# Spreading the expert weight casts, and moving two weight loads earlier, in a two-layer hybrid backbone

**Profile.** How to read it: one execution, slowest core, us unless ns; L and a number is a source line. 1 busy time by engine, 2 the same in 40 slices (tenths; PEclk the granted TensorE clock), 3 DMA queues, 4 the chain that set the end, 5 groups by cost and what they waited for, 6 DMA issues and landing times.

```text
span 3941.5 us, 58926 instructions; the slowest of 8 cores (3886.9 to 3941.5 us)
## 1 busy us (share of the span) xinstructions
PE 3315.7 (84%) x20417; PEld 1907.2 (48%) x20731; DVE 1626.7 (41%) x3064; ACT 1438.6 (36%) x2214; POOL 450.8 (11%) x458
## 2 busy tenths in 40 slices
PE   3788888883489999777888887089999999999998
PEld 3244333331145554223333333067777777777776
DVE  1443777764144444534677765112222222222222
ACT  2544587881331111454388873011111111111111
POOL 0000101011000000000200013321111111111111
PEclk9889999996799999888999998589999999999999
DMA  8124498999967652701399999835344445445211
GB/s 196 22 39 81 53 110 97 106 105 122 211 83 95 115 81 48 93 3 43 47 109 111 107 113 170 206 132 198 91 146 146 148 141 157 142 136 164 62 28 23
DMA packets 215888, 421.80 MB, mean 107 GB/s; under 512 B 31952, under 2 KB 152272, under 8 KB 207312
## 3 DMA queue, kind: packets, MB, share of 16 engines
q0 software_dynamic: 186432, 347.15, 53.4%
q1 hardware_dynamic: 29168, 70.85, 6.0%
HBM read 833.76 MB, written 192.73 MB: 260 GB/s over the span
## 4 chain that ended last, share of the span: by engine, by line
PE 68%; DVE 9%; ACT 8%; issue 8%; DMA 4%; another core or an unknown queue 2%; POOL 1%; DVEq 0%; ACTq 0%; SPq 0%; POOLq 0%
PE psall L244 67%; ACT pt L271 2%; DVE rec L309 2%; DMA out<-xrow 2%; DMA xin<-x 2%; ACT L271 1%; DVE xT L298 1%; DVE tmp L298 1%; DVE oe L305 1%; DVE t L298 1%; POOL hs L338 1%; ACT sq L271 1%; ACT hb L271 1%; DVE kf L305 1%
## 5 line engine op out<-in xcount | busy, mean ns | idle before, releaser
L244 PE MATMUL psall<-hTt,wb 128*128 128x256 bf16 x8096 | 908.9, 273 | 6.3 <-ACT hTt L271 6.3
L244 PEld LDWEIGHTS psall<-hTt,wb 128*128 128x128 bf16 x8096 | 791.9, 98 | 126.6 <-issue 9.7
L271 ACT ACTIVATE pt<-psall,rk 128x1024 bf16<-128x1024 f32 (+1 forms) x592 | 619.2, 1092 | 123.4 <-PE psall L244 122.0
L275 DVE TENSOR_TENSOR aT<-sg,psall 128x256 bf16<-128x256 f32 x506 | 213.2, 421 | 1017.0 <-PE psall L244 1010.2
L271 ACT ACTIVATE sg<-psall 128x256 f32<-128x256 f32 (+1 forms) x524 | 204.8, 391 | 1022.9 <-PE psall L244 1003.8
L244 PE MATMUL psall<-hT,wr 128*128 128x512 bf16 (+1 forms) x1722 | 349.3, 360 | 104.5 <-DMA wr<-ffn_w_down 97.3
L244 PE MATMUL psall<-wb,aT 128*128 128x512 bf16 x1887 | 429.8, 379 | 7.2
L244 PE MATMUL psall<-pt,va 128*128 128x512 bf16 (+1 forms) x1096 | 343.6, 386 | 54.8 <-DVE oe L305 48.1
L244 PE MATMUL psall<-qf,kf 96*128 96x512 bf16 x1168 | 356.7, 386 | 20.4 <-ACT pt L271 13.7
L244 PEld LDWEIGHTS psall<-hT,wr 128*128 128x128 bf16 x1760 | 172.5, 98 | 274.4 <-issue 110.4
L244 PEld LDWEIGHTS psall<-wb,aT 128*128 128x128 bf16 x2024 | 198.0, 98 | 209.6
(11 more groups left out here) (230 smaller groups left out, 2982.2 us busy)
## 6 DMA issues: line engine op xcount, KB each, us to landing
wsc<-moe_w_gate POOLq DMA_DIRECT2D x40, 1024.0 KB, 70.9
wsc<-moe_w_up POOLq DMA_DIRECT2D x40, 1024.0 KB, 79.0
wsc<-moe_w_down POOLq DMA_DIRECT2D x40, 1024.0 KB, 88.9
wb<-wsc SPq DMA_DIRECT2D x5, 3072.0 KB, 21.1
adab<-ada_w POOLq DMA_DIRECT2D x8, 1536.0 KB, 13.7
hs<-zt SPq DMA_DIRECT2D x23, 520.0 KB, 25.5
hld<-hs SPq DMA_DIRECT2D x23, 520.0 KB, 4.4
xin<-x SPq DMA_DIRECT2D x16, 512.0 KB, 14.6
```

Source lines behind the costliest of these rows:

```text
L244: return s.op("pe", lambda: nc.tensor.matmul(out.ap, lhsT=lhsT.ap, rhs=rhs.ap, start=start, stop=stop), reads=[lhsT, rhs], writes=[out])
L271: return s.op("act", lambda: nc.scalar.activation(out=out.ap, in_=in_.ap, func=func, **kw), reads=rd, writes=wr)
L275: return s.op(eng, lambda: e.tensor_tensor(out=out.ap, in0=a.ap, in1=b.ap, op=op), reads=[a, b], writes=[out])
```

**Starting point.**

| what | value |
|---|---|
| time, median of 3 runs | 4086.34 us |
| the three times | 3958.15, 4086.34, 4189.79 us |
| profiled execution, span of its slowest core | 3941.5 us |
| spans of the eight cores | 3886.9 to 3941.5 us |
| TensorE (PE) busy | 3315.7 us (84%) |
| VectorE (DVE) / ScalarE (ACT) / GpSimd (POOL) busy | 41% / 36% / 11% |
| software DMA queue | 347.15 MB, 53.4% of 16 engines' span |

**Task.**

```python
for l in range(DEPTH):                                  # DEPTH = 2
    cols = _adaln(x, mix_norm_g[l], shift, scale) @ w_in[l]
    attn = _attend(q, k, v)                             # q, k, v from cols by w_uq[l], w_ukv[l]
    conv = _conformer_conv(cols[..., OFF_CONV:OFF_FOUR], ...)
    four = _fourier_mix(cols[..., OFF_FOUR:IN_COLS])
    x = x + gate * (jnp.concatenate([attn, conv, four], axis=-1) @ w_out[l])
    x = x + gate2 * _channel_mixer(_adaln(x, ffn_norm_g[l], shift2, scale2), l, ...)

def _swiglu(h, wg, wu, wd):
    return (jax.nn.silu(h @ wg) * (h @ wu)) @ wd
# layer 0: _swiglu with ffn_w_gate, ffn_w_up, ffn_w_down; layer 1: top 2 of 8 experts, each a _swiglu
```

**Modification.** Casts are issued at other places: four in each layer's projection, two in its convolution and one before its attention preparation; 14 within layer 0's attention and 11 within layer 1's, where there were 18 in each and one just ahead of each; nine in layer 0's feed-forward network, where there were six; none at the end of layer 1's attention. The attention weights (`wq`, `wkn`, `wv`) are loaded ahead of the Fourier sums into memory of their own. At the start of the last attention head the attention weights and the latents are released, and in layer 0 the first feed-forward chunk is loaded into the memory that comes free; the second `wr` buffer is taken after attention, as both were. Three small tensors are allocated once, ahead of the layers.

```diff
--- before.py
+++ after.py
@@ -898,7 +898,18 @@
                    w_in_d[l, :, 640:672].rearrange("(k p) c -> p k c", p=128)], "w_in")
         return t
 
+    def ffn_first(t):
+        wload([t[:, 0:4096].w(lambda a: a.rearrange("p (k f) -> p k f", k=8)),
+               t[:, 4096:8192].w(lambda a: a.rearrange("p (k f) -> p k f", k=8)),
+               t[:, 8192:12288].w(lambda a: a.rearrange("p (i d) -> p i d", i=4))],
+              [fg_d[0][:, 0:512].rearrange("(k p) f -> p k f", p=128),
+               fu_d[0][:, 0:512].rearrange("(k p) f -> p k f", p=128),
+               fd_d[0][0:512, :].rearrange("(i p) d -> p i d", p=128)], "wr0")
+
     w_in_next = [None]
+    kr2 = P.alloc("kr2", [128, 18], F32)
+    rk = [P.alloc("rk", [128, 18], F32) for _ in range(2)]
+    gqk = P.alloc("gqk", [96, 1], F32)
 
     for l in range(nlayers):
         last = (l == 1)
@@ -946,7 +957,6 @@
         cqn = P.alloc("cqn", [128, 3, TT], BF16)
         ckvn = P.alloc("ckvn", [128, 2, TT], BF16)
         krf = P.alloc("krf", [96, TT], BF16)
-        kr2 = P.alloc("kr2", [128, 18], F32)
         uT = P.alloc("uT", [128, 2, TT], BF16)
         uTr = P.alloc("uTr", [128, 2, SEQ // 2], BF16)
         P.memset(uTr[:, :, 0:1], 0.0, eng="pool")
@@ -1039,8 +1049,6 @@
         for f in mk_adaln(0):
             f()
         for si in range(len(streams)):
-            if l == 1 and 1 <= si <= 3:
-                cast()
             nxt = mk_adaln(si + 1) if si + 1 < len(streams) else []
             un = proj_units(si)
             done = 0
@@ -1051,6 +1059,8 @@
                     nxt[done]()
                     done += 1
             ada_rest()
+            if si < 4:
+                cast()
         adaln_free(AS)
         P.release(*hbs, raw, sqr, rs2, sg1, w_in, sqk)
         if last:
@@ -1106,6 +1116,8 @@
             if k >= 1:
                 conv_b(cjobs[k - 1][1], cjobs[k - 1][2], cjobs[k - 1][3], k - 1)
             ada_rest()
+            if k in (1, 3):
+                cast()
         P.release(dg, ypx, ypc)
         while adk0[0] < 8 and l == 0:
             ada_rest()
@@ -1143,6 +1155,17 @@
         conv_b(cjobs[-1][1], cjobs[-1][2], cjobs[-1][3], len(cjobs) - 1)
         P.release(*[C_[k_] for C_ in cset for k_ in C_], mu, var)
         load_dft(1)
+        wq = P.alloc("wq", [128, 3, 768], BF16, top=True)
+        wqr = P.alloc("wqr", [128, 3, 8, 96], BF16, top=True)
+        wkn = P.alloc("wkn", [128, 2, 8, 64], BF16, top=True)
+        wv = P.alloc("wv", [128, 2, 8, 64], BF16, top=True)
+        with nc.allow_non_contiguous_dma(reason="mla weight split"):
+            ov, iv = [wq[:, :, :]], [w_uq_d[l].rearrange("(k p) c -> p k c", p=128)]
+            for kc in range(2):
+                src = w_ukv_d[l, kc * 128:(kc + 1) * 128, :].rearrange("p (h c) -> p h c", h=8)
+                ov += [wkn[:, kc, :, :], wv[:, kc, :, :]]
+                iv += [src[:, :, 0:64], src[:, :, 64:128]]
+            wload(ov, iv, "w_mla")
         qs = [P.alloc("qs", [128, 512], F32) for _ in range(2)]
         for c in range(2):
             for scn in range(8):
@@ -1188,19 +1211,9 @@
                     if hook is not None:
                         hook()
 
-        wq = P.alloc("wq", [128, 3, 768], BF16)
-        wqr = P.alloc("wqr", [128, 3, 8, 96], BF16)
-        wkn = P.alloc("wkn", [128, 2, 8, 64], BF16)
-        wv = P.alloc("wv", [128, 2, 8, 64], BF16)
+        cast(1)
+        wq4 = wq[:, :, :].w(lambda a: a.rearrange("p k (h c) -> p k h c", h=8))
         P.memset(wqr[:, :, :, 0:64], 0.0)
-        with nc.allow_non_contiguous_dma(reason="mla weight split"):
-            ov, iv = [wq[:, :, :]], [w_uq_d[l].rearrange("(k p) c -> p k c", p=128)]
-            for kc in range(2):
-                src = w_ukv_d[l, kc * 128:(kc + 1) * 128, :].rearrange("p (h c) -> p h c", h=8)
-                ov += [wkn[:, kc, :, :], wv[:, kc, :, :]]
-                iv += [src[:, :, 0:64], src[:, :, 64:128]]
-            wload(ov, iv, "w_mla")
-        wq4 = wq[:, :, :].w(lambda a: a.rearrange("p k (h c) -> p k h c", h=8))
         for kc in range(3):
             P.ts(wqr[:, kc, :, 64:80], wq4.w(lambda a: a[:, kc, :, 80:96]), -1.0, ALU.mult)
             P.copy(wqr[:, kc, :, 80:96], wq4.w(lambda a: a[:, kc, :, 64:80]))
@@ -1213,10 +1226,8 @@
         tset = [dict(sq=P.alloc("sqq", [96, 512], BF16), sk=P.alloc("sqk", [64, 512], BF16), t1=P.alloc("t1", [96, 512], F32), t2=P.alloc("t2", [96, 512], F32)) for _ in range(NSET)]
         for T in tset:
             T["rs"] = T["t2"]
-        rk = [P.alloc("rk", [128, 18], F32) for _ in range(2)]
         for i_ in range(2):
             P.copy(kf[i_][64:96, :], krf[64:96, :])
-        gqk = P.alloc("gqk", [96, 1], F32)
         P.tt(gqk[0:64, :], vcol(l, V_QN, 1, 64), vcol(l, V_KN, 1, 64), ALU.mult)
         P.copy(gqk[64:96, :], V(vcol(l, V_QN, 1, 96).ap[64:96], "SB", vecs.base, vecs.base + vecs.nbytes))
         Ct = lambda g0, n: rope[0:96, g0:g0 + n]
@@ -1330,8 +1340,9 @@
         pend = {}
         small = []
         perh = len(its) // NH
-        cstep = (len(its) - 36) // 18
-        cat = set(range(3, 3 + 18 * cstep, cstep))
+        ncast = 11 if last else 14
+        cstep = (len(its) - 48) // ncast
+        cat = set(range(2, 2 + ncast * cstep, cstep))
         for t in range(len(its) + LA):
             if t in cat:
                 cast()
@@ -1343,6 +1354,10 @@
                         pend[h + 1] = Prep(h + 1, perh - 5)
                     else:
                         P.release(*[T[k_] for T in tset for k_ in ("sq", "sk", "t1", "t2")])
+                        P.release(wq, wqr, wkn, wv, cqn, ckvn, krf)
+                        if not last:
+                            wr = [P.alloc("wr", [128, 12288], BF16)]
+                            ffn_first(wr[0])
                         if last:
                             moe = moe_layer()
                             next(moe)
@@ -1387,17 +1402,10 @@
                 small.pop(0)()
         for f_ in small:
             f_()
-        P.release(wq, wqr, wkn, wv, *qf, *kf, *va, *pt, *rec, *rk, *oe, gqk, cqn, ckvn, krf, kr2)
+        P.release(*qf, *kf, *va, *pt, *rec, *oe)
         dump_sb("mixa%d" % l, mixa, [128, 4, TT])
-        wr = None
         if not last:
-            wr = [P.alloc("wr", [128, 12288], BF16) for _ in range(2)]
-            wload([wr[0][:, 0:4096].w(lambda a: a.rearrange("p (k f) -> p k f", k=8)),
-                   wr[0][:, 4096:8192].w(lambda a: a.rearrange("p (k f) -> p k f", k=8)),
-                   wr[0][:, 8192:12288].w(lambda a: a.rearrange("p (i d) -> p i d", i=4))],
-                  [fg_d[0][:, 0:512].rearrange("(k p) f -> p k f", p=128),
-                   fu_d[0][:, 0:512].rearrange("(k p) f -> p k f", p=128),
-                   fd_d[0][0:512, :].rearrange("(i p) d -> p i d", p=128)], "wr0")
+            wr.append(P.alloc("wr", [128, 12288], BF16))
         if last:
             cast(len(casts))
             next(moe)
@@ -1503,8 +1511,10 @@
                         down_part(bi - 1)
                     if jobn >= 1 and bi in (1, 3):
                         ada_next()
-                    if jobn <= 3 and bi == 1:
-                        cast(2 if jobn <= 1 else 1)
+                    if bi == 2:
+                        cast(1)
+                    if jobn in (1, 2, 3) and bi == 4:
+                        cast(1)
                 if jobn == len(groups) - 2:
                     P.release(wr[jobn % 2])
                     w_in_next[0] = w_in_load(1)
```

**After the run.** The kernel now needs 3.5% less time.

The changed kernel is faster: its time is 0.9648 of that of the kernel before, with a 95% interval from 0.9574 to 0.9721. Its undisturbed executions took 3820.58 and 3822.92 us, those of before 3950.56 and 3958.15 us. The medians over all executions (4021.43 and 4022.24 us) do not show this, because in about half of the executions of either kernel one die ran at a lower granted clock; they are left out of every comparison. The profiled execution spans 3821.8 us on its slowest core, where it was 3941.5 us, so 119.7 us are to be explained.

What follows compares the result with a forecast made beforehand. TensorE was taken to bound most of the kernel, but to wait for DMA where the change acts. 90 + 10 + 30 + 35 - 10 = 155 us from 3958 gave about 3803; forecast 3800 us, 8 in 10 between 3740 and 3920.

Steps and rivals of the forecast that it cites:

- The first chunk asked for a head early, 90 of 97.3 us: Layer 0's feed-forward start: loading its first weight chunk a head early, behind fewer casts, removes 90 of TensorE's 97.3 us wait.
- The early attention weights, 10 of 12.6 us: Before attention: loading the attention weights early removes 10 of the 12.6 us that TensorE waits for them in two waits.
- The gap of 33.87 us among the scatters falls, 30 us: Behind layer 1's attention: with the cast backlog gone, the 33.87 us gap between GpSimd's scatters falls, counted as 30 us.
- Row stores land sooner, 35 of 72 us: Behind layer 1's attention: token-row stores land nearer 4.8 than 14.9 us, winning 35 of their about 72 us on the chain.
- Moved casts collide with DFT and modulation loads, 10 us back: At the casts' new places: they collide with DFT and modulation loads, estimated to cost 10 us of the gain.
- The strongest way to the other side: new waits as long as those removed: Second chunk among zero fills after attention, and casts in projection and convolution, make waits as long as those removed: 3980 us.

**Why the time fell, and where the prediction was right and wrong.**

**The main cause is the number of casts that stood in GpSimd's queue ahead of its other DMAs.** In the kernel before GpSimd issued 19 casts for layer 0's attention in bursts of six, stood some 150 us in each next one, and came to the first feed-forward chunk only at 953.42 us, 68 us after attention's last matmul; TensorE waited 97.3 us for it (65.2 to 100.1 us on the eight cores). The queue cost twice: the chunk went out late, and then its last load took 75.1 us to land behind the cast ahead of it. Moving the casts alone, with both weight loads as before, measured 0.9684 of the time before (0.9647 to 0.9721), the same within the intervals as the full change (0.9648, from 0.9574 to 0.9721), and left no wait for the chunk, whose last load landed after 32.9 us. Both loads early with the casts where they were took 3940.88 and 3942.16 us, against 3942.66 to 3957.06 us of before, and TensorE waited 92.8 us.

**The time.** 3800 us was forecast and 3820.58 and 3822.92 us came; the way and nearly the size were right, but one step of the reasoning was wrong and two terms were mis-sized, both to the side of too much gain: 155 us were counted, and 119.7 us lie between the profiled executions.

**"The first chunk asked for a head early, 90 of 97.3 us."** The amount was right (93.4 us between attention and the feed-forward network) and the step wrong in what it put first, so that the fit is in part luck. The prediction named both the early request and fewer casts ahead of it, but took the request's place in the program for what mattered and the casts for a detail. With the request early and the casts where they had been the load was issued at 950.53 us, as late as before, because GpSimd issues in order and stood 152.31 us in a cast. With the casts moved and the request as before it was issued at 909.30 us, and that was soon enough. The Trainium skill, page "DMA: Bandwidth & Descriptors", section "SWDGE vs HWDGE vs iDMA", states that the software path of GpSimd has only one queue allocated, whose rings the DMA engines drain. The trace agrees: the profile shows one software queue (347.15 MB), the chunk went out 2.46 us after the cast that GpSimd stood in, and its three loads landed behind that cast in the order of issue, about 1011, 1021 and 1030 us after about 1001 us.

**"The early attention weights, 10 of 12.6 us."** The size was about right, and a price was missed. The waits did go. In the median of the eight cores the first attention matmul of layer 1 came at 1887.8 us with the casts alone moved, at 1878.7 us with the weights early as well, and at 1878.9 us when the chunk's request alone was put back: about 9 us, from one profiled execution of each. In layer 1 the stretch from the first output projection to attention took 50.8 us in the changed kernel, 58.9 us before, and 64.5 us with the casts alone moved. The price is the new wait for a DFT table, 9.1 us on the slowest core: all eight cores of the changed kernel have one, and no core of the kernel before or of the one with the casts alone moved.

**"The gap of 33.87 us among the scatters falls, 30 us."** Right: 73.3 us from the first to the last scatter became 39.7 us, 33.6 us less. With both loads early and the casts where they had been a gap of 43.66 us stood there.

**"Row stores land sooner, 35 of 72 us."** The mechanism was right and the size too large, a mis-sized term: from the end of layer 1's attention to the first scatter 22.5 us were won. The stores landed in 2.7 us instead of 14.9 us, sooner than the 4.8 us that the prediction took as the aim, but the same stretch holds the output projection and the transposes of TensorE, which ran beside the stores: TensorE was busy for 84.7 of its 136.3 us before and 80.1 of 113.8 us after, and the chain there is now 49.0% TensorE's.

**"Moved casts collide with DFT and modulation loads, 10 us back."** The mechanism was right, and this term was mis-sized: layer 0's attention starts 32.9 us later on the slowest core, 22.9 us later in the median of the eight. In it are 19.4 us of waiting for a modulation load, which was issued at 283.89 us behind a cast of 264.99 us and landed 32.8 us later, and the 9.1 us for a DFT table. With the casts alone moved the median is 469.3 us, so they make some 21 of the 22.9 us. With the seven casts ahead of that attention moved into the feed-forward network behind it, attention started 27.6 us earlier. The prediction had read the DMA engines' low share in these slices as room. But a cast takes some 28 us (18 of them from 445.56 to 950.96 us in the kernel before), and a modulation load whose median is 9.7 us then lands, behind it, after the matmul that wants it.

**"The strongest way to the other side: new waits as long as those removed."** That was new waits from casts in other stages. It did not come in the change, but with 16 casts in place of 9 in layer 0's feed-forward network it did come: 57.4 us for modulation weights, 45.0 us for layer 1's projection weights, and 3896.06 to 3900.59 us, about 75 us above the changed kernel. Where these seven casts would cost nothing was not found.

**What to carry to other kernels.**

In this kernel a DMA that waits for nothing was not spaced by its place between matmuls: its engine ran ahead, six casts in 15 us, and then every later DMA of that engine stood behind them, however early it was written in the program. What helped was to hand the stage no more casts than it has time for: 14 at some 28 us in 437 us of attention, not 19. So read the issuing engine's own timeline before moving a load forward; the long idle time with the cause "issue" named the culprit here, and the wait of TensorE named only the victim. Idle DMA engines are room for background traffic only where no load that is soon wanted follows it.

**What the runs showed of the hardware.**

GpSimd did not slow down evenly under many casts: it issued up to six (at most 3 MB each, 18 DMAs) within 15 us, and then, where more casts followed, mostly stood 137 to 161 us, so that the idle time comes in large pieces and a load right behind a burst pays most of one. That a full queue holds it is read from these bursts; no record shows the queue's filling itself.

A backlog of software DMAs also slowed loads that SyncE issues on the other queue: in the stretch ahead of layer 0's attention a DFT table landed in 6.7 us before and in 18.9 us in the changed kernel, with casts and the early attention weights beside it. The row stores landed in 14.9 us behind the backlog of casts and in 2.7 us without it. The Trainium skill, page "DMA: Bandwidth & Descriptors", section "Issuing engines are not separate DMA queues", says that DMAs of all issuing engines run interleaved on the same 16 DMA engines; these numbers agree.
